# Query projection of the routing: 512 and 64 columns of tokens per product instead of 288 and 288

## The chip, the cores and the metric

The kernel runs on one core of one Trainium2 chip. The metric is device time in microseconds (us) of the whole launch; the median of three runs of the kernel before is 5859.01 us (5856.02 to 5861.28). One execution was profiled, and all rows below are from it.

## The reference

One step of a decoder layer over 576 tokens: 512 of a new sequence and 64 of eight sampled sequences (8 tokens each). After a mixing part (RWKV-7, retention, merge and output projection) comes PEER, a retrieval of single-neuron experts. The change lies in its first step, the queries:

```python
def peer(x, peer_wq, peer_keys, peer_u, peer_v):      # x: tokens x 2048
        q = (xb @ peer_wq).reshape(PEER_BLOCK, PEER_HEADS, 2, PEER_QDIM // 2)
        s = jnp.einsum('bhpd,hpnd->bhpn', q, peer_keys).astype(F32)
        sv, si = lax.top_k(s, PEER_TOPK)
```

There are 8 heads with 2 queries of 128 features each, so `peer_wq` is 2048 x 2048, and every query is scored against 128 keys. The 16 best scores of each side are combined, and the 16 best pairs name the experts of a token, whose values are weighted by a softmax and a GELU.

## The kernel before

Activations lie with the features on the 128 partitions and the tokens along the free dimension: a tile is 128 x 16 x 576 (16 chunks `c` of 128 features, T = 576 tokens). Each large product is made of float32 values split in two parts of the type fp32r: `high`, a rounded cast by ScalarE, and `low`, the rest, by VectorE (L140). A product in full precision is the sum of three: high weights by high activations, high weights by low activations, low weights by high activations. A PSUM bank holds 512 float32 columns, so 576 tokens need two; everywhere the kernel splits them in two halves of HT = 288.

`gates_stage` (from L1896) holds the routing, the first of the expert matrices and the gates. The engines run their own programs side by side and meet at semaphores. The part around the change is `route`, one call per head (8 turns; the first is unrolled, the others are a loop), and one turn serves the two queries x = 0, 1 of the head:

- SyncE loads the weights `w` of one query (1 MB), ScalarE casts them to `wh` (L2270), VectorE makes `wl` (L140).
- TensorE, `route(i, first_turn)`: for each x and each of the 16 chunks c six products of 288 columns, into the banks 2x (first half of the tokens) and 2x + 1 (second half). L2178 is high by high, L2179 high weights by low activations, L2182 low weights by high activations; L2178 and L2179 alternate over the two halves h, then L2182 follows for both. Before chunk 0 it waits for `wl` and for the copy that freed the banks. In the first turn, x = 1 runs three chunks behind x = 0 and each chunk waits for its low part (`n_low`), which VectorE is making at that time, in turns with the normalisation.
- ScalarE copies the finished query (576 columns out of two banks) to `qt` in one instruction (L2263) and signals `q0` or `q1`.
- TensorE multiplies `qt` with the keys (L2189, plain float32, five products per x, each recorded twice), after both projections of the turn; ScalarE copies the scores to `sc` (L2274, L2275), VectorE picks the 16 best (from L2416).

In the last turn ScalarE and VectorE prepare the first tile of the expert matrix `peer_u` instead of query weights; TensorE goes on with its products (L2135, L2136, L2139), which have the same pattern of 288 columns. The retention part earlier in the kernel has products with few columns: L1236 multiplies a 128 x 128 state with the 8 tokens of one sampled sequence. L1252 sums squares with a matrix of ones, 288 columns in plain float32. L2160 builds the gates later, plain float32, 128 columns. The final stages, with the most time, are the value products L2755 to L2757.

Of the kernel before, what the change touches and what calls it, by code (L numbers as in the profile page):

```python
# [28 lines left out]
P = 128  # L29
D = 2048  # L30
DC = D // P
# [3 lines left out]
T = TP + TS  # L35
HT = T // 2
# [67 lines left out]
def halves(ap):  # L104

    return ap.rearrange("p (a b) -> p a b", a=2)
# [1335 lines left out]
def out_stage(nc, K, a, m_high, m_low, x1):  # L1442

    m, bh = K.merged_into, K.ob_high
    with ExitStack() as ctx:
# [3 lines left out]
        def sem(name):  # L1449
            return ctx.enter_context(nc.semaphore("mo_" + name))  # L1450

        todo = list(range(K.gates_made, 2 * DC))
        G0 = 3
        PAIRED = (len(todo) - G0) // 2
        assert G0 + 2 * PAIRED == len(todo) and PAIRED % 2
        units = [(x, j) for x in "abo" for j in range(DC)]
        deep = {"a": PAIRS, "b": DC, "o": DC}
        weights = {"a": a["w_pa"], "b": a["w_pb"], "o": a["w_out"]}
        first = {x: units.index((x, 0)) for x in "abo"}
        KH, JOINS, PRODUCTS = DC // 2, 7, 7 * PAIRED  # L1460
        MADE, SPLIT = G0 + PRODUCTS, G0 - 1 + PRODUCTS
# [44 lines left out]
        first_in, second_in = quarter_in[0:2], quarter_in[2:4]  # L1506
        QUARTERS = [32 * ((PAIRED + 1) // 2), 32 * (PAIRED // 2)] * 2
        tok_high, tok_low = sem("tokens_high"), sem("tokens_low")
# [22 lines left out]
        def _(sp):  # L1531
# [9 lines left out]
            def load_part(p, n):  # L1541
                sp.dma_start(part_of(p, n), gate_weights(todo[G0 + 2 * p + n // 2])[:, KH * (n % 2):KH * (n % 2) + KH, :])\
                    .then_inc((first_in if n % 2 == 0 else second_in)[p % 2], 16)
# [33 lines left out]
            for n in (A11, A21, A12, A22):  # L1577
                load_part(1, n)
            for p in range(PAIRED):
                if p < PAIRED - 2:  # L1580
                    sp.wait_ge(summed_w, 4 * p + 3)
# [314 lines left out]
def gates_stage(nc, K, a, slots):  # L1896
# [4 lines left out]
    EARLY = 4 * NTT  # L1901
    MIDDLE = EARLY + 2 * NST
    PLAIN = MIDDLE + 4
    PAIRED = (ROWS - PLAIN) // 2
    KH = DC // 2
    slots_at = nc.sbuf_base - 4 * 3 * NTT * P
    x1, gain = K.normed_by
    with ExitStack() as ctx:
        def sem(name):
            return ctx.enter_context(nc.semaphore("ah_" + name))  # L1910
# [6 lines left out]
        def over(name, shape, place, dt=F32):  # L1917
            return nc.alloc_sbuf_tensor_at("ah_" + name, shape, dt, offset=place), place + 4 * int(np.prod(shape[1:]))
# [7 lines left out]
        wh, base = over("wh", [P, 2, DC, P], base, F32R)  # L1926
        wl, keys_at = over("wl", [P, 2, DC, P], base, F32R)
        keys, base = over("keys", [P, 2 * PH, NK], keys_at)
        qt, base = over("qt", [P, 2, T], base)
# [43 lines left out]
        assert tsum[2].manual_sbuf_range[0] <= hidden_at and hidden_at + 8 * R * T <= temps_at + 8 * DC * P  # L1973
        K.weighed_from = PLAIN

# [5 lines left out]
        a_s = Steps(sem("route_scalar"), ["q0", "w0", "q1", "w1", "s0", "s1"])  # L1981
# [28 lines left out]
        def raw(p, n):  # L2010
            return (u, u2)[p % 2][:, n // 2, KH * (n % 2):KH * (n % 2) + KH, :]
# [4 lines left out]
        def bank(j):  # L2016
            return K.ps[:, (j + 4) % 8, 0:HT]
# [19 lines left out]
        def _(sp):  # L2037
# [22 lines left out]
            def tile(t, s, more):  # L2060
                if more:
                    sp.wait_ge(lowered, t + 1)
                    sp.dma_start(u[:, s, :, :], a["peer_u"][t + 2]).then_inc(loaded[s], 16)
                sp.wait_ge(gelu, t + 3)
                sp.dma_start(K.h[t], hs[:, s, :]).then_inc(kept[s], 16)
# [8 lines left out]
            def part(p, n):  # L2074
                sp.dma_start(raw(p, n), a["peer_u"][PLAIN + 2 * p + n // 2, :, KH * (n % 2):KH * (n % 2) + KH, :])\
                    .then_inc((first_in if n % 2 == 0 else second_in)[p % 2], 16)

            def gates(p, s):
                sp.dma_start(gate[s][:, :].rearrange("p (s t) -> p s t", t=TC), K.gates[:, :, PLAIN + 2 * p + s, :])\
                    .then_inc(gate_in[s], 16)  # L2080

            def keep(p, s):
                sp.wait_ge(weighed, 2 * p + 2 - s)
                sp.dma_start(K.h[PLAIN + 2 * p + s], hs[:, s, :]).then_inc(kept[s], 16)

            tile(PLAIN - 3, 1, True)
            sp.wait_ge(lowered, PLAIN - 1)
# [39 lines left out]
        def _(pe):  # L2127
# [35 lines left out]
            def route(i, first_turn):  # L2163
                lag = 3 if first_turn else DC
                for step in range(DC + lag):
                    for x in range(2):
                        c = step - lag * x
                        if not 0 <= c < DC:
                            continue
                        z = K.ps[:, 2 * x:2 * x + 2, 0:HT]  # L2170
                        if c == 0:
                            pe.wait_ge(v_s.sem, v_s.of(i, f"w{x}", 1))
                            pe.wait_ge(a_s.sem, a_s.of(i, f"q{x}", 1))
                        if first_turn and x == 0:
                            pe.wait_ge(n_low, c + 1)
                        for h in range(2):
                            m = slice(HT * h, HT * h + HT)
                            pe.matmul(z[:, h, :], wh[:, x, c, :], K.hh[:, c, m], start=(c == 0), stop=False)  # L2178
                            pe.matmul(z[:, h, :], wh[:, x, c, :], K.hl[:, c, m], start=False, stop=False)  # L2179
                        for h in range(2):  # L2180
                            m = slice(HT * h, HT * h + HT)
                            last = pe.matmul(z[:, h, :], wl[:, x, c, :], K.hh[:, c, m], start=False, stop=(c == DC - 1))  # L2182
                        if c == DC - 1:
                            last.then_inc(pe_s.step(f"q{x}"), 1)
                for x in range(2):
                    pe.wait_ge(a_s.sem, a_s.of(i, f"q{x}"))
                    for n in range(NTT):
                        m = P if n < NTT - 1 else TS
                        last = pe.matmul(K.ps[0:m, 4 + 2 * x + n // 4, NK * (n % 4):NK * (n % 4) + NK],  # L2189
                                         qt[:, x, P * n:P * n + m], keys[:, 2 * i + x, :], start=True, stop=True)  # L2190
                    last.then_inc(pe_s.step(f"s{x}"), 1)

            for h in range(2):
                last = pe.matmul(K.ps[:, h, 0:HT], K.ones[:, :], K.ssq[:, h * HT:(h + 1) * HT], start=True, stop=True)
            last.then_inc(summed_n, 1)
            pe_s.ahead(pe)
            pe.wait_ge(keyed, 16)
            route(0, True)
            with pe.Fori(1, PH) as i:
                route(i, False)  # L2200
# [13 lines left out]
            for p in range(PAIRED):  # L2214
                for i, (name, (bh, bl)) in enumerate(order):
# [15 lines left out]
                    for c in range(KH):  # L2231
                        pe.matmul(bank(j), ph[:, c, :], bh[:, c, :], start=(c == 0), stop=False)  # L2232
                        pe.matmul(bank(j), ph[:, c, :], bl[:, c, :], start=False, stop=False)  # L2233
                        last = pe.matmul(bank(j), pl[:, c, :], bh[:, c, :], start=False, stop=(c == KH - 1))  # L2234
# [3 lines left out]
        def _(act):  # L2238
# [21 lines left out]
            def route(i, last):  # L2260
                for x in range(2):
                    act.wait_ge(pe_s.sem, pe_s.of(i, f"q{x}"))
                    act.copy(halves(qt[:, x, :]), K.ps[:, 2 * x:2 * x + 2, 0:HT]).then_inc(a_s.step(f"q{x}"), 1)  # L2263
                    if last:
                        act.wait_ge(loaded[x], 16)
                        act.copy(uh[:, x, :, :], u[:, x, :, :]).then_inc(split, 1)
                        act.drain().then_inc(a_s.step(f"w{x}"), 1)
                    else:
                        act.wait_ge(wt, 32 * i + 16 * x + 32)
                        act.copy(wh[:, x, :, :], w[:, :, :]).then_inc(a_s.step(f"w{x}"), 1)  # L2270
                for x in range(2):
                    act.wait_ge(pe_s.sem, pe_s.of(i, f"s{x}"))
                    act.wait_ge(v_s.sem, v_s.of(i, str(x), 1))
                    act.copy(sc[:, x, 0:4, :], K.ps[:, 4 + 2 * x, :].rearrange("p (n k) -> p n k", n=4))  # L2274
                    act.copy(sc[0:TS, x, 4, :], K.ps[0:TS, 5 + 2 * x, 0:NK]).then_inc(a_s.step(f"s{x}"), 1)  # L2275
            every_turn(act, PH, route)

            def turns16(t, s):
# [874 lines left out]
def build(nc, a):  # L3153
    K = Kit()
    with ExitStack() as ctx:
# [45 lines left out]
        with nc.sbuf_tensor("hn2_low", [P, DC, T], F32R) as K.hl:  # L3201
            with nc.sbuf_tensor("hn2", [P, DC, T], F32) as hn2:
                norm_stage(nc, K, "n2", x1, hn2, g2[:, 0, :], parts=(K.hh, K.hl))
            with nc.sbuf_tensor("slots", [P, 3, NTT * P], F32) as slots:
                with (nc.sbuf_tensor("top_v", [P, NTT, 2 * PH, TOPK], F32) as top_v,
                      nc.sbuf_tensor("top_i", [P, NTT, 2 * PH, TOPK], F32) as top_i):
                    route_stage(nc, K, a, top_v, top_i)
                    pick_stage(nc, K, a, top_v, top_i, slots)
                gates_stage(nc, K, a, slots)
            experts_stage(nc, K, a, x1)  # L3210
# [24 lines left out]
```

## Time and profile before

| | |
|---|---|
| median of three runs | 5859.01 us (5856.02 to 5861.28) |
| span of the profiled execution | 5850.3 us |
| TensorE matmuls busy | 5750.6 us (98%), 48619 records |
| TensorE weight loads busy | 5594.9 us (96%), 48619 records |
| VectorE / ScalarE / GpSimd busy | 3821.5 (65%) / 2286.9 (39%) / 490.7 us (8%) |
| granted TensorE clock, mean | 0.995 |
| first and last product of the query projection | start at 2510.1 and 2739.0 us |

The page gives no total time of the profiled execution beside its span. Busy is the time in which at least one record of the engine is open. A record of a matmul lasts from its start to its modelled end, and records overlap; the distance between two starts tells what a product costs in a stream, not its duration. A weight load (LDWEIGHTS, called PEld) has a record of its own and lies beside the products. The clock is a share of full speed: 1.00 is 2.4 GHz, 0.5 is 1.2 GHz.

### The profile page before, as it was taken

What the parts mean: (1) busy time and instruction counts of PE and PEld (TensorE: products, weight loads), DVE (VectorE), ACT (ScalarE), POOL (GpSimd) and SP (SyncE); (2) the same over time, 40 slices, a digit from 0 to 9 for tenths busy, and PEclk for the clock granted to TensorE, in tenths of its full rate; (3) what the DMA queues carried; (4) which work ended last, traced back from release to release, by engine and by line L of the source; (5) the groups of instructions that cost most, each with busy time, mean ns of one, the idle gap of its engine ahead of it and who ended that gap; (6) DMA issues with size and microseconds to landing.
All of it is one profiled execution on the core that took longest, in us unless ns stands there. A gap on an engine that the chain in (4) does not pass through costs nothing. (4 is left out here: it accounts for less than half of the span.)

```text
span 5850.3 us, 112850 instructions
## 1 busy us (share of the span) xinstructions
PE 5750.6 (98%) x48619; PEld 5594.9 (96%) x48619; DVE 3821.5 (65%) x4806; ACT 2286.9 (39%) x2840; POOL 490.7 (8%) x324
## 2 busy tenths in 40 slices
PE   8999999999999999989999999999999999999999
PEld 7888889999999999989999999999999999999998
DVE  5565653232357533267876687777778888889898
ACT  4333322222233322122234443333335556555655
POOL 1000000000000000000026651111110000000000
PEclk9999999999999999999999999999999999999999
DMA  3111113232223433221334445555554333335642
GB/s 103 45 44 47 43 55 126 88 110 88 107 98 126 155 125 138 90 97 69 107 117 160 160 158 150 149 148 146 150 149 168 130 120 110 141 119 144 176 125 85
DMA packets 374407, 682.04 MB, mean 117 GB/s; under 512 B 219616, under 2 KB 234976, under 8 KB 346464
## 3 DMA queue, kind: packets, MB, share of 16 engines
q1 hardware_dynamic: 366928, 656.81, 34.1%
q10 hardware_dynamic: 7056, 19.00, 0.8%
q8 instruction: 337, 5.52, 0.4%
q14 instruction: 86, 0.70, 0.0%
HBM read 562.37 MB, written 113.37 MB: 116 GB/s over the span
## 5 line engine op out<-in xcount | busy, mean ns | idle before, releaser
L2755 PE MATMUL ps<-va_h_high,va_v_high 128*128 128x288 f32 x3584 | 1056.2, 295 | 10.5 <-DVE va_h_low L140 7.6
L2757 PE MATMUL ps<-va_h_high,va_v_low 128*128 128x288 f32 x3584 | 1057.6, 295 | 0.0
L2756 PE MATMUL ps<-va_h_low,va_v_high 128*128 128x288 f32 x3584 | 1056.5, 295 | 0.0
L2755 PEld LDWEIGHTS ps<-va_h_high,va_v_high 128*128 128x128 f32 x3584 | 673.4, 188 | 11.3 <-DVE va_v_low L140 7.8
L2757 PEld LDWEIGHTS ps<-va_h_high,va_v_low 128*128 128x128 f32 x3584 | 673.3, 188 | 0.0
L2756 PEld LDWEIGHTS ps<-va_h_low,va_v_high 128*128 128x128 f32 x3584 | 673.3, 188 | 0.0
L140 DVE TENSOR_TENSOR ah_ul<-ah_u,ah_uh 128x1024 fp32r<-128x1024 f32 (+1 forms) x288 | 435.1, 1511 | 212.3 <-ACT ah_uh L2309 161.1
L140 DVE TENSOR_TENSOR rwkv_wl<-ret_w,rwkv_wh 128x2048 fp32r<-128x2048 f32 (+1 forms) x137 | 258.5, 1887 | 375.0 <-ACT rwkv_wh L1270 312.1
L1165 PE MATMUL ps<-rwkv_hn_high,rwkv_wh 128*128 128x288 f32 x1632 | 479.4, 309 | 0.6 <-PEq L225 0.6
L1166 PE MATMUL ps<-hn_low,rwkv_wh 128*128 128x288 f32 x1632 | 455.3, 294 | 0.0
L2135 PE MATMUL ps<-hn_high,ah_uh 128*128 128x288 f32 x1536 | 431.3, 297 | 4.9 <-DVE ah_ul L140 4.8
L2136 PE MATMUL ps<-hn_low,ah_uh 128*128 128x288 f32 x1536 | 425.9, 291 | 0.0
L2309 ACT CAST ah_uh<-ah_u 128x1024 fp32r<-128x1024 f32 x240 | 251.7, 1050 | 378.6 <-PE ps L2234 370.8
L2233 PE MATMUL ps<-hn_low,ah_uh 128*128 128x288 f32 x1280 | 378.8, 296 | 0.0
L2234 PE MATMUL ps<-hn_high,ah_ul 128*128 128x288 f32 x1280 | 378.2, 295 | 0.0
L2232 PE MATMUL ps<-hn_high,ah_uh 128*128 128x288 f32 x1280 | 375.5, 293 | 0.4 <-DVE ah_ul L140 0.4
L1169 PE MATMUL ps<-rwkv_hn_high,rwkv_wl 128*128 128x288 f32 x1632 | 347.8, 294 | 0.0
L2364 POOL TENSOR_TENSOR ah_rows<-ah_hot,slots 128x512 f32<-128x512 f32 x144 | 283.4, 1993 | 658.5 <-DVE ah_hot L2497 658.5
L2139 PE MATMUL ps<-hn_high,ah_ul 128*128 128x288 f32 x1536 | 326.5, 294 | 0.0
L140 DVE TENSOR_TENSOR va_v_low<-va_v,va_v_high 128x1024 fp32r<-128x1024 f32 x256 | 301.9, 1220 | 35.7 <-ACT va_v_high L2796 32.8
L1165 PEld LDWEIGHTS ps<-rwkv_hn_high,rwkv_wh 128*128 128x128 f32 x1632 | 307.8, 189 | 13.6 <-issue 11.4
L642 PE MATMUL ps<-rwkv_hn_high,rwkv_wh 128*128 128x288 f32 (+1 forms) x992 | 301.8, 320 | 17.1 <-DVE hn_low L140 9.4
(493 smaller groups left out, 14853.7 us busy)
## 6 DMA issues: line engine op xcount, KB each, us to landing
va_v<-peer_v SPq DMA_DIRECT2D x96, 1024.0 KB, 5.4
ah_u<-peer_u SPq DMA_DIRECT2D x160, 512.0 KB, 6.5
ah_u<-peer_u SPq DMA_DIRECT2D x48, 1024.0 KB, 5.2
ret_w<-w_ret SPq DMA_DIRECT2D x46, 1024.0 KB, 4.8
h_kept<-ah_h SPq DMA_DIRECT2D x128, 288.0 KB, 2.3
gates<-ah_stage SPq DMA_DIRECT2D x12, 3072.0 KB, 9.6
ah_hidden<-h_kept SPq DMA_DIRECT2D x60, 576.0 KB, 5.0
ah_v<-peer_v SPq DMA_DIRECT2D x30, 1024.0 KB, 4.9
```

The lines of the kernel that those rows point to most:

```text
L140: return dve.tensor_tensor(out, whole, high.bitcast(F32), ALU.subtract)
L1165: pe.matmul(z[:, h, :], w, K.high[:, c, t], start=(c == 0), stop=False)
L1166: pe.matmul(z[:, h, :], w, K.low[:, c, t], start=False, stop=False)
L1169: last = pe.matmul(z[:, h, :], v, K.high[:, c, t], start=False, stop=(c == DC - 1))
L2135: pe.matmul(Z[s][:, x, :], uh[:, s, c, :], K.hh[:, c, m], start=(c == 0), stop=False)
L2136: pe.matmul(Z[s][:, x, :], uh[:, s, c, :], K.hl[:, c, m], start=False, stop=False)
L2232: pe.matmul(bank(j), ph[:, c, :], bh[:, c, :], start=(c == 0), stop=False)
L2233: pe.matmul(bank(j), ph[:, c, :], bl[:, c, :], start=False, stop=False)
L2234: last = pe.matmul(bank(j), pl[:, c, :], bh[:, c, :], start=False, stop=(c == KH - 1))
L2755: pe.matmul(z, ah[:, r, f], th[:, q, r, :], start=begin, stop=False, skip_group_check=True)
L2756: pe.matmul(z, ah[:, r, f], tl[:, q, r, :], start=False, stop=False, skip_group_check=True)
L2757: done = pe.matmul(z, al[:, r, f], th[:, q, r, :], start=False, stop=r == R - 1, skip_group_check=True)
```

## The change

The first product of each kind covers the tokens 0 to 511 (one whole bank), the second the tokens 512 to 575. All three products of one width now follow one another. The banks stay 2x and 2x + 1, now filled with 512 and 64 columns, and ScalarE's copy to `qt` becomes two, 512 and 64 columns, with the signal on the second. The other stages keep 288 and 288.

```diff
     PLAIN = MIDDLE + 4
+    WIDE = 4 * P
...
-                        z = K.ps[:, 2 * x:2 * x + 2, 0:HT]
+                        z = (K.ps[:, 2 * x, 0:WIDE], K.ps[:, 2 * x + 1, 0:T - WIDE])
                         if c == 0:
                             pe.wait_ge(v_s.sem, v_s.of(i, f"w{x}", 1))
                             pe.wait_ge(a_s.sem, a_s.of(i, f"q{x}", 1))
                         if first_turn and x == 0:
                             pe.wait_ge(n_low, c + 1)
-                        for h in range(2):
-                            m = slice(HT * h, HT * h + HT)
-                            pe.matmul(z[:, h, :], wh[:, x, c, :], K.hh[:, c, m], start=(c == 0), stop=False)
-                            pe.matmul(z[:, h, :], wh[:, x, c, :], K.hl[:, c, m], start=False, stop=False)
-                        for h in range(2):
-                            m = slice(HT * h, HT * h + HT)
-                            last = pe.matmul(z[:, h, :], wl[:, x, c, :], K.hh[:, c, m], start=False, stop=(c == DC - 1))
+                        for h, m in enumerate((slice(0, WIDE), slice(WIDE, T))):
+                            pe.matmul(z[h], wh[:, x, c, :], K.hh[:, c, m], start=(c == 0), stop=False)
+                            pe.matmul(z[h], wh[:, x, c, :], K.hl[:, c, m], start=False, stop=False)
+                            last = pe.matmul(z[h], wl[:, x, c, :], K.hh[:, c, m], start=False, stop=(c == DC - 1))
...
-                    act.copy(halves(qt[:, x, :]), K.ps[:, 2 * x:2 * x + 2, 0:HT]).then_inc(a_s.step(f"q{x}"), 1)
+                    act.copy(qt[:, x, 0:WIDE], K.ps[:, 2 * x, 0:WIDE])
+                    act.copy(qt[:, x, WIDE:T], K.ps[:, 2 * x + 1, 0:T - WIDE]).then_inc(a_s.step(f"q{x}"), 1)
```

## Rows read from the trace of the kernel before

**Rows 1.** The page: the span, and each engine's busy time, share and instructions.
```profile
span 5850.3 us, 112850 instructions
PE 5750.6 (98%) x48619; PEld 5594.9 (96%) x48619; DVE 3821.5 (65%) x4806; ACT 2286.9 (39%) x2840; POOL 490.7 (8%) x324
```
**Rows 2.** Stretch of routing: length, busy us (records) by engine, clock, DMA share, GB/s.
```profile
2519.00:2739.00 220.00, 220.00 (x1640) 215.91 (x1639) 139.80 (x622) 51.59 (x67) 0.00 (x0) 1.00 0.20 72
```
**Rows 3.** Waits, 2540 to 2740 us: us in total, times, longest.
```profile
ACT ah_qt L2263 <- PE ps L2182: 144.2, 15, 12.0
DVE ah_wl L140 <- ACT ah_wh L2270: 60.6, 8, 8.7
...
PEld ps L2189 <- issue: 1.2, 7, 0.2
PEld ps L2178 <- issue: 1.2, 7, 0.2
```
**Rows 4.** Line L2178: duration ns min/median/max, first and last start; the others have 512 too.
```profile
L2178 PE MATMUL ps<-hn_high,ah_wh x512: 295/297/578, 2510.1 to 2738.6; 128*128 128x288 f32 x171
```
**Rows 5.** Timeline of TensorE at full clock: start us, us, line; first product of units.
```profile
2543.39 0.29 PE L2178 MATMUL ps<-hn_high,ah_wh 128*128 128x288 f32 x1
...
2549.78 0.29 PE L2178 MATMUL ps<-hn_high,ah_wh 128*128 128x288 f32 x1
```
**Rows 6.** Timeline of the first turn, products (PE) and weight loads (PEld).
```profile
2511.66 0.44 PE L2178 MATMUL ps<-hn_high,ah_wh 128*128 128x288 f32 x1
...
2513.10 0.44 PE L2178 MATMUL ps<-hn_high,ah_wh 128*128 128x288 f32 x1
...
2516.39 0.40 PE L2178 MATMUL ps<-hn_high,ah_wh 128*128 128x288 f32 x1 [1.65 <-DVE hn_low L140]
...
2510.05 0.29 PEld L2178 LDWEIGHTS ps<-hn_high,ah_wh 128*128 128x128 f32 x1 [9.67 <-issue]
2510.22 0.33 PEld L2179 LDWEIGHTS ps<-hn_low,ah_wh 128*128 128x128 f32 x1
...
2511.66 0.33 PEld L2179 LDWEIGHTS ps<-hn_low,ah_wh 128*128 128x128 f32 x1
2511.91 0.33 PEld L2178 LDWEIGHTS ps<-hn_high,ah_wh 128*128 128x128 f32 x1
```
**Rows 7.** Products of 8 columns: the timeline, and durations of their loads.
```profile
974.29 1.06 PE L1236 MATMUL ps<-ret_qd,ret_r 128*128 128x8 f32 x8
...
974.29 0.97 PEld L1236 LDWEIGHTS ps<-ret_qd,ret_r 128*128 128x128 f32 x8
...
L1236 PEld LDWEIGHTS ps<-ret_qd,ret_r x256: 186/192/192, 974.3 to 1661.8; 128*128 128x128 f32 x128
```
**Rows 8.** Timeline of weight loads where a run of fp32r products starts.
```profile
2741.94 0.19 PEld L2135 LDWEIGHTS ps<-hn_high,ah_uh 128*128 128x128 f32 x1 [0.17 <-issue]
...
2742.05 0.19 PEld L2136 LDWEIGHTS ps<-hn_low,ah_uh 128*128 128x128 f32 x1
...
2742.18 0.19 PEld L2135 LDWEIGHTS ps<-hn_high,ah_uh 128*128 128x128 f32 x1
```
**Rows 9.** Plain float32 products of 288 columns: timeline and durations.
```profile
1000.89 1.86 PE L1252 MATMUL ps<-ret_o,ones 128*128 128x288 f32 x7
...
L1252 PE MATMUL ps<-ret_o,ones x8: 403/406/406, 1000.9 to 1002.6; 128*128 128x288 f32 x8
```
**Rows 10.** ScalarE's copies, 2540 to 2740 us, grouped: busy us, mean ns.
```profile
L2263 ACT COPY ah_qt<-ps 128x576 f32<-128x576 f32 x15 | 9.6, 641 | 144.2 <-PE ps L2182 144.2
L2274 ACT COPY ah_sc<-ps 128x512 f32<-128x512 f32 x14 | 8.2, 584 | 0.0
...
L2275 ACT COPY ah_sc<-ps 64x128 f32<-64x128 f32 x14 | 3.7, 262 | 0.0
```
**Rows 11.** Timeline at the end of the last turn.
```profile
2739.34 0.64 ACT L2263 COPY ah_qt<-ps 128x576 f32<-128x576 f32 x1 [10.35 <-PE ps L2182]
...
2740.49 1.28 PEld L2189 LDWEIGHTS ps<-ah_keys,ah_qt 128*128 128x128 f32 x10 [0.17 <-issue]
```
**Rows 12.** Stretch of the gates stage, columns as in rows 2.
```profile
3020.00:3400.00 380.00, 378.11 (x3048) 377.93 (x3047) 251.36 (x151) 174.11 (x170) 249.79 (x128) 1.00 0.41 157
```

## The prediction

> **What bounds the kernel now.** I read the page first: TensorE is busy for 98% of the span [rows 1], so time on it is time of the kernel unless a stage waits. Next the stretches: from 2519 to 2739 us, nearly the whole routing, TensorE is busy for 220.00 of 220.00 us at full clock, while VectorE works 139.80 and ScalarE 51.59 us [rows 2]. Then the waits there: ScalarE waited 144.2 us for the last product of a projection and VectorE 60.6 us for ScalarE, the weight loads of the keys and of the projection idled 1.2 us each, on "issue" [rows 3]. So TensorE sets the pace, and the others have room. The end time is that of the projection's products, one after another.
>
> Each of L2178, L2179 and L2182 has 512 products of 288 columns, 1536 in all, one record each with one weight load each [rows 4]. That is 256 units (a unit is one chunk c of one x) of six products. The timeline gives their price by starts: eight units from 2543.39 to 2549.78 us are 6.39 us, 799 ns a unit, 133 ns a product [rows 5]. The 295 to 300 ns of a record are latency, not price; products overlap. At the half clock (1.2 GHz) a unit takes 1.44 us, 2511.66 to 2513.10, 240 ns a product [rows 6], which is 0.833 ns a column and nothing more. At the full clock (2.4 GHz) the same columns would need 120 ns, so 13 ns of the 133 are an excess.
>
> **What the change does to a unit.** Before: six products of 288 columns. After: three of 512 and three of 64. The columns are the same 1728, and so is the count of products and weight loads. Nothing is saved; the question is whether short and long products cost as much in sum as equal ones. They do only if a product's price is columns plus a constant.
>
> *The 64-column product.* The nearest rows are the 8-column products of the retention (L1236), with the same 128x128 weights: eight weight loads go by in 0.97 us, the last of them 0.19 long, so (0.97 - 0.19)/7 = 111 ns from one to the next, though eight columns need only 3 to 7 ns [rows 7]. The weight load is what they pay for. Those are plain float32 weights; that this kind (fp32r) loads at the same rate shows where a run of them starts: the first load of L2135 begins at 2741.94, the next at 2742.05, 110 ns later, and only from the third on is it the pace of the products, 130 ns [rows 8]. That only one load runs ahead shows at the half clock: there a load needs no more than 170 ns (2510.05 to 2510.22), yet later loads start 250 ns apart, each with a product: load and product at 2511.66 both [rows 6]. So a load takes about 110 ns at the full clock, and the next begins when the product before it has started. A product's price is then the greater of its own columns and the load that follows it. Today 120 ns of columns just cover 110 ns of load. With 64 columns, 27 ns, the load is bare: 111 ns. The bounds: 133 ns if the 133 of today is in truth the pace of this kind's loads, and 40 ns (27 + 13) if loads can hide elsewhere. I take 111, as the row with short products has it.
>
> The two loads 110 ns apart are of this very kind [rows 8]. Against that stands a rule of the Trainium skill (TensorE: Matmul & The Clock Gate, "Weight-path perf modes — Fast Weight Load (FWL) and DoubleRow"): a full 128-column weight of a type other than FP32 is loaded over four buses at once, and so faster. Were fp32r such a type, the short products would hide their loads and a unit would stay near 799 ns; by the row it goes to about 1020. The row decides, and it shows no fast load.
>
> *The 512-column product.* 512 x 0.4167 = 213.3 ns of columns, which cover the load. To it comes the excess. It is 2 ns in the float32 products of 288 columns, where seven take 1.86 us with the last 0.406 long: (1.86 - 0.406)/6 = 242 ns against 240 [rows 9]. It is 13 ns in this projection; if that is a fixed sum per product the price is 226.7, if it grows with the columns (133.3/288 per column) 237. Bounds 216 and 237; I take 229, nearer to the fixed sum, since the same single load lies beside each product.
>
> *A unit.* 3 x 229 + 3 x 111 = 1020 ns, against 799: +221. From below 3 x 216 + 3 x 111 = 981 (+182), from above 3 x 237 + 3 x 133 = 1110 (+311).
>
> *How many units pay.* In the first turn the units wait for VectorE's low parts of the chunks: after three units TensorE stood idle 1.65 us, until 2516.39 [rows 6]. These three run at the half clock. There a long product takes 512 x 0.833 = 427 ns and a short one, by its load, 170, so a unit takes 1.79 instead of 1.44 us; three cost 1.05 us more, which the wait takes up. Without that cover it would be those 1.05 us. From there on TensorE is never idle for more than an issue. So 253 units pay: 253 x 0.221 = 56 us.
>
> *The copy of the queries.* One ScalarE copy of 576 columns, 642 ns, becomes two. The 512-column copy out of PSUM takes 584 ns by L2274, and 64 columns at most the 262 ns that 64 partitions of 128 columns take in L2275 [rows 10]: 0.85 us together, 0.2 more. The copy of x = 1 starts at 2739.34, and the weight loads of the scores that read it start at 2740.49, after those of x = 0 [rows 11]. With 0.85 us it ends at 2740.19. What hides it is the scores of x = 0, so nothing. Without that cover it would be 0.2 x 8 = 1.6 us. The semaphore is on the second copy, and behind it on ScalarE stands only the next weight cast, whose consumers gain 3.5 us a projection.
>
> *What else moves.* The order of products within a chunk changes (wl now stands third, and once more at the end); both halves of the weights are waited for before the chunk, so no wait is added. The other engines get 7 us more a turn, which nobody needs. After the routing the stages are bound by TensorE again [rows 1], so the delay is passed on whole. The clock: units have more idle cells than before, 1728 columns in 1020 ns instead of in 799. In the stretch from 3020 to 3400 us, where float32 products of 128 columns with their own loads run amid the 288-column ones, the granted clock stays 1.00 [rows 12]; I take no loss.
>
> **The sum.** +56 us on the profiled execution, whose span is 5850.3 us. The page gives no total of that execution beside it; the median of the three runs, 5859.01, is 8.7 us above, and I put that down to what lies around the span and leave it unchanged. 5859 + 56 = 5915 us. With the bounds of a unit the likeliest case holds +46 (5905) to +79 (5938).
>
> **Rivals.**
>
> 1. Not slower: the loads stay hidden. A unit has 6 x 110 = 660 ns of loads and 720 ns of columns; if two loads could pass under one 512-column product, or if a load of this kind took less than 40 ns, all would be covered. The sum is then 720 + 6 x 13 = 799, no change: 5859. For it: TensorE's loads do overlap its products today. Against it: the loads at the half clock, which start with the product before though they could start earlier [rows 6], and the 110 ns of rows 8. 3 in 100.
>
> 2. Faster. As 1, and the excess of 13 ns belongs to a 288-column product alone, whose columns barely cover the load: with 2 ns on each product a unit is 720 + 12 = 732 ns, 67 less, x 253 = -17 us: 5842. It decides where a load plus its handover is longer than the columns (133 against 120), and has that price only if the short products' loads vanish under the long ones. For it: at the half clock, where the columns take 240 ns, the excess is nil [rows 6]. Against it: the 111 ns of the short products [rows 7]. The Trainium skill speaks for it in TensorE: Matmul & The Clock Gate, "Back-to-back issue gap", where a gap is N/2.4 plus 2.5 ns, and about 60 cycles for up to 64 columns; a unit would be 3 x 216 + 3 x 25 = 723 ns, an estimate from that page, and the rows of short products (111 ns) don't agree with it. 3 in 100.
>
> 3. Much slower: products of this kind with so few columns are run like plain float32, in two passes with a load each, as the keys' and the 8-column products are recorded (two records per product). A short product then costs 222 ns, a unit 3 x 229 + 3 x 222 = 1353, +554 x 253 = +140 us: 5999. For it: nothing in this trace has fewer than 288 columns of the kind. Against it: nothing either, but one pass is all that is recorded now. 6 in 100.
>
> 4. The clock falls. If the thinner stream lets the clock drop to its lower level for a part of the turn, a unit there costs 1.79 us instead of 1.02; for a tenth of the units that is 25 x 0.77 = 19 us more, 5934. Against it rows 12. 4 in 100.
>
> **Chances.** 84 for the forecast, 3, 3, 6 and 4 for the rivals. A measurement of this kernel tells a change from none at about 0.2%, 12 us. Slower by more: 84 + 6 + 4 = 94. Same: 3. Faster: rival 2, 3. The range is 5905 to 5932 (+46 to +73): it leaves out the rivals (16) and the end of the forecast's own case where both upper bounds meet (a product of 512 at 237 and a load at 133), together about 2 in 10.
>
> **What would show it.** In the changed kernel's trace the weight loads that follow a 64-column product start 110 ns apart and those beside 512 columns about 229 (the sum of three of each 1.02 us); a unit's six records stay six. TensorE's routing stage ends 56 us later, with no new waits; the copy of x = 1 ends before the second scores. If the short products' loads stand closer than 100 ns, the forecast is wrong on the load; if there are nine or more records a unit, rival 3 holds; if the granted clock is below 1 between 2519 us and the end of the routing, rival 4.

## The result, and the profile after

The changed kernel takes 5925.71 us in the median of four runs (5918.14 to 5930.28), the kernel before 5860.15 us in four (5856.02 to 5863.24). The ratio is 1.0107, with a 95% interval of 1.0095 to 1.0119: it is slower by 66 us. The profiled execution took 5930.28 us, 1.8 us more than its span.

The first lines of the page, after. They answer to [rows 1]:
```profile
span 5928.5 us, 112866 instructions
PE 5830.8 (98%) x48619; PEld 5639.7 (95%) x48619; DVE 3821.4 (64%) x4806; ACT 2286.6 (39%) x2856; POOL 490.6 (8%) x324
```
TensorE has exactly as many records as before, and is busy 80 us longer. ScalarE has 16 instructions more, the second copies. VectorE's and ScalarE's busy time have not moved. So it is the same work with a higher price, on one engine.

Line L2178 after (duration ns min/median/max, first and last start; the three lines of the projection have 512 products each), which answers to [rows 4]:
```profile
L2178 PE MATMUL ps<-hn_high,ah_wh x512: 193/370/794, 2522.9 to 2816.9; 128*128 128x512 f32 x86, 128*128 128x64 f32 x85
```
One record per product, short or long: there is no second pass.

The timeline of TensorE after: the routing's first product, the end of its first wait, one unit fifteen units before another, and the first product of the stage behind the routing. They answer to [rows 5, 6, 8]:
```profile
2522.93 0.77 PE L2178 MATMUL ps<-hn_high,ah_wh 128*128 128x512 f32 x1 [8.87 <-DVE hn_low L140]
...
2529.24 0.79 PE L2178 MATMUL ps<-hn_high,ah_wh 128*128 128x512 f32 x1 [0.36 <-DVE hn_low L140]
...
2605.24 0.48 PE L2178 MATMUL ps<-hn_high,ah_wh 128*128 128x512 f32 x1
...
2620.74 0.48 PE L2178 MATMUL ps<-hn_high,ah_wh 128*128 128x512 f32 x1
...
2819.99 0.40 PE L2136 MATMUL ps<-hn_high,ah_uh 128*128 128x288 f32 x1
```
Fifteen units take 15.50 us, 1.033 us each, against 0.799. The two spans are now cut at these marks. Up to the first product of the projection: 2510.09 before, 2522.93 after, +12.8 us. From there to the first product behind the routing (2741.94 before): 231.9 and 297.1, +65.2. Behind it: 3108.4 and 3108.5, nothing. The 12.8 us ahead of the routing lie in stages that the change doesn't touch, and are chance of the execution: in three profiles of the changed kernel the projection starts at 2522.9, 2511.6 and 2521.3, in two of the kernel before at 2510.1 and 2517.5. The granted clock accounts for it. One stretch of the retention part, in the columns of [rows 2], first before, then after (the third number from the end is the clock):
```profile
1075.00:1088.00 13.00, 13.00 (x90) 11.68 (x90) 3.79 (x3) 3.89 (x4) 0.00 (x0) 1.00 0.24 82
```
```profile
1075.00:1088.00 13.00, 13.00 (x56) 12.61 (x56) 2.29 (x1) 3.88 (x4) 0.00 (x0) 0.50 0.21 81
```
Ahead of the routing such stretches at half the clock add up to 32 us before and 59 us after, and half of the 27 us between them is 13. So the profiled spans differ by 78 us, the medians by 66, and the time from the first product of the projection to the first product behind it is the cleaner measure; I call it the routing below.

Where the price is, the weight loads of one unit show (start us, us, PEld):
```profile
2605.22 0.19 PEld L2178 LDWEIGHTS ps<-hn_high,ah_wh 128*128 128x128 f32 x1
2605.33 0.19 PEld L2179 LDWEIGHTS ps<-hn_low,ah_wh 128*128 128x128 f32 x1
2605.56 0.19 PEld L2180 LDWEIGHTS ps<-hn_high,ah_wl 128*128 128x128 f32 x1
2605.80 0.19 PEld L2178 LDWEIGHTS ps<-hn_high,ah_wh 128*128 128x128 f32 x1
2606.03 0.19 PEld L2179 LDWEIGHTS ps<-hn_low,ah_wh 128*128 128x128 f32 x1
2606.14 0.19 PEld L2180 LDWEIGHTS ps<-hn_high,ah_wl 128*128 128x128 f32 x1
2606.25 0.19 PEld L2178 LDWEIGHTS ps<-hn_high,ah_wh 128*128 128x128 f32 x1
```
A load starts with the product before it. From 2605.33 to 2606.03 three loads lie beside three long products, 0.70 us or 234 ns each. From 2606.03 on the products are short and the next loads are 110 ns apart. Both numbers repeat in every unit at the full clock.

The starts of the products themselves mislead here. The same unit:
```profile
2605.24 0.48 PE L2178 MATMUL ps<-hn_high,ah_wh 128*128 128x512 f32 x1
2605.56 0.39 PE L2179 MATMUL ps<-hn_low,ah_wh 128*128 128x512 f32 x1
...
2606.03 0.19 PE L2178 MATMUL ps<-hn_high,ah_wh 128*128 128x64 f32 x1
2606.05 0.28 PE L2179 MATMUL ps<-hn_low,ah_wh 128*128 128x64 f32 x1
```
The first long product seems to cost 0.32 us and the first short one 0.02. A record can begin while its own weights are still being loaded: that of the first long product begins 0.02 us after its load, which takes 0.11. So where widths alternate, the distance between products that stand at the same place in their units is the price of the units between, and the distance between neighbours isn't a price; the loads show how it divides.

The waits from 2540 to 2819 us, which answer to [rows 3]:
```profile
ACT ah_qt L2261 <- PE ps L2180: 222.8, 16, 18.2
DVE ah_wl L140 <- ACT ah_wh L2269: 121.1, 13, 19.4
...
PEld ps L2187 <- issue: 1.4, 8, 0.2
PEld ps L2178 <- issue: 1.2, 7, 0.2
```
TensorE waits for no other engine in this stretch, as before; ScalarE and VectorE wait longer, since they get 7 us more a turn. The copy at the end of the last turn, which answers to [rows 10, 11]:
```profile
2817.31 0.58 ACT L2261 COPY ah_qt<-ps 128x512 f32<-128x512 f32 x1 [14.04 <-PE ps L2180]
2817.79 0.22 ACT L2262 COPY ah_qt<-ps 128x64 f32<-128x64 f32 x1
...
2818.54 1.28 PEld L2187 LDWEIGHTS ps<-ah_keys,ah_qt 128*128 128x128 f32 x10 [0.17 <-issue]
```
It is over at 2818.01, half a us before the loads that need it.

And the clock. Three stretches after, in the columns of [rows 2]; the third number from the end is the granted clock:
```profile
2523.00:2542.00 19.00, 18.64 (x57) 15.70 (x58) 19.00 (x26) 9.35 (x14) 0.00 (x0) 0.50 0.15 56
2543.00:2560.00 17.00, 17.00 (x101) 14.79 (x99) 1.50 (x3) 0.21 (x1) 0.00 (x0) 1.00 0.00 1
2560.00:2817.00 257.00, 257.00 (x1518) 222.53 (x1516) 127.12 (x603) 46.51 (x73) 0.00 (x0) 1.00 0.17 61
```
For 19 us after the first product TensorE ran at half its clock (1.2 GHz); before, it was back by the end of the first wait, 6 us in. At the half clock a unit takes 1.92 us, and seven units are more than before at this price: 7 x 0.89 = 6.2 us. The rest of the 65.2 is the unit at full clock, 253 x 0.234 = 59.2.

### The profile page after: what moved, and what is told of

Read it like the earlier page. It is cut to its first block and busy times, and to the rows that moved or that the text cites. A ratio compares the mean times of both kernels' runs of the same rounds, so it can differ in the third digit from the quotient of the medians.

```text
span 5928.5 us, 112866 instructions
## 1 busy us (share of the span) xinstructions
PE 5830.8 (98%) x48619; PEld 5639.7 (95%) x48619; DVE 3821.4 (64%) x4806; ACT 2286.6 (39%) x2856; POOL 490.6 (8%) x324
```

## The experiments

The load theory: a product costs the greater of its own columns and the load of the weights behind it, 110 ns for 128 columns of weights. All runs were compared with the kernel before on the same chip.

**e1_order: the order alone.**
```diff
                             pe.matmul(z[:, h, :], wh[:, x, c, :], K.hl[:, c, m], start=False, stop=False)
-                        for h in range(2):
-                            m = slice(HT * h, HT * h + HT)
                             last = pe.matmul(z[:, h, :], wl[:, x, c, :], K.hh[:, c, m], start=False, stop=(c == DC - 1))
```


> The order of the change alone: 288 and 288 columns as before, but the three products of one half follow one another (high x high, high x low, low x high). Load theory (the price of a product is the greater of its columns and the 110 ns weight load behind it): no short product, so a unit stays at 0.80 us and the time within 0.2% of before. Rival, the order itself costs (another bank after every third product, the low weights twice in the middle of the stream): a unit of up to 1.03 us, +60 us.

Ratio 1.0004 (0.9994 to 1.0015). Two starts of the same product, 15 units apart, in this kernel's timeline:
```profile
2610.41 0.30 PE L2178 MATMUL ps<-hn_high,ah_wh 128*128 128x288 f32 x1
...
2622.50 0.30 PE L2178 MATMUL ps<-hn_high,ah_wh 128*128 128x288 f32 x1
```
12.09 us, 806 ns a unit; the order costs 7 ns a unit at most, 2 us in all. The change is not slow by its order.

**e2_alternate: long and short by turns.**
```diff
-                        for h, m in enumerate((slice(0, WIDE), slice(WIDE, T))):
-                            ...
+                        for part, (ww, tok) in enumerate(((wh, K.hh), (wh, K.hl), (wl, K.hh))):
+                            for h, m in enumerate((slice(0, WIDE), slice(WIDE, T))):
+                                last = pe.matmul(z[h], ww[:, x, c, :], tok[:, c, m], start=(c == 0 and part == 0),
+                                                 stop=(c == DC - 1 and part == 2))
```


> 512 and 64 columns, but alternating: each long product is followed by the short one of the same kind. Load theory with one load ahead: three long products at 234 ns, three short ones at 110 ns, a unit of 1.03 us as in the changed kernel, +60 to +66 us over before. Rival, loads share the time of their neighbours (two loads of 110 ns fit under one long product of 213 ns, which consecutive short products prevented): 720 ns of columns and small sums, a unit of about 0.80 us, no change to before.

Ratio 1.0114 (1.0099 to 1.013). Fifteen units in its timeline (each row is a long product with the short one behind it):
```profile
2602.07 0.50 PE L2179 MATMUL ps<-hn_high,ah_wh 128*128 128x512 f32 x2
...
2617.47 0.50 PE L2179 MATMUL ps<-hn_high,ah_wh 128*128 128x512 f32 x2
```
15.40 us, 1.027 us a unit. Its weight loads, each row a pair:
```profile
2602.05 0.30 PEld L2179 LDWEIGHTS ps<-hn_high,ah_wh 128*128 128x128 f32 x2
2602.39 0.30 PEld L2179 LDWEIGHTS ps<-hn_low,ah_wh 128*128 128x128 f32 x2
```
The second load of a pair, 0.19 long, starts 0.11 us after the first (0.30 - 0.19), the next pair 0.23 us after that. So beside each long product some 120 ns pass in which no load starts, and the short product behind it gains nothing from that. This is the run that tells a load that is hidden only by the product just before it from loads that share the time of all their neighbours: rivals 1 and 2 of the prediction fall here.

**e3_halfw: narrower weights in the short products.**
```diff
+                            f = P if h == 0 else 64
-                            pe.matmul(z[h], wh[:, x, c, :], K.hh[:, c, m], start=(c == 0), stop=False)
+                            pe.matmul(z[h][0:f], wh[:, x, c, 0:f], K.hh[:, c, m], start=(c == 0), stop=False)
...
```


> Leaves out half of the features in the 64-column products: their weights are 128x64 instead of 128x128; the 512-column products and the order are as in the changed kernel. Load theory (a load costs by the columns of the weights, 64 columns 55 ns): after the last long product the load is hidden, two short products are followed by a load of 55 ns, one by a full load of 110: 3 x 234 + 55 + 55 + 110 = 0.92 us a unit, some 28 us less than the changed kernel. Rival, a short product of this kind has a floor of its own of 110 ns: a unit stays at 1.03 us.

5889.3 us, ratio 1.0053 (1.0037 to 1.0068). The routing takes 263.8 us, 27 less than the changed kernel's where its clock recovers early (290.8, below), and 28 were expected; the 263.8 hold some 1.5 us from a short return to the half clock (below). Its weight loads:
```profile
2605.37 0.14 PEld L2179 LDWEIGHTS ps<-hn_high,ah_wh 128*64 128x64 f32 x1
2605.60 0.14 PEld L2180 LDWEIGHTS ps<-hn_low,ah_wh 128*64 128x64 f32 x1
2605.66 0.14 PEld L2181 LDWEIGHTS ps<-hn_high,ah_wl 128*64 128x64 f32 x1
2605.72 0.19 PEld L2179 LDWEIGHTS ps<-hn_high,ah_wh 128*128 128x128 f32 x1
2605.83 0.19 PEld L2180 LDWEIGHTS ps<-hn_low,ah_wh 128*128 128x128 f32 x1
```
The products have the same 64 columns of tokens, but where the weights behind them are 64 wide, the distance is 60 ns instead of 110 (2605.60 to 2605.66, and the same to 2605.72; over all units 55 and 59); where they are 128 wide, it is 110 as before. It is the load that a short product pays for, and it goes by the width of the weights. The last long product lies beside a narrow load (2605.37 to 2605.60) and still takes 230 ns, so the excess of the long ones over their columns doesn't go by the width of the load beside them. A long product with no load beside it is in none of these runs.

**e4_w384 and e7_w448: the width.**
```diff
-    WIDE = 4 * P
+    WIDE = 384
```
(448 in e7_w448.)

> 384 and 192 columns. Load theory: 192 columns are 80 ns and still short of the load (110 ns); 384 columns at the 0.457 ns a column of the changed kernel are 176 ns: 3 x 176 + 3 x 110 = 0.86 us a unit, +59 ns x 253 = +15 us, and a few us more if the clock stays low longer at the start. Excess as a fixed sum of 21 ns a product: 3 x 181 + 3 x 110 = 0.87 us, +19 us. Rival, any product narrower than 256 columns falls to a slower mode: the same +60 us or more as with 64 columns.

> 448 and 128 columns. 128 columns are 53 ns, again less than a load: the short products cost 110 ns as with 64 and 192 columns. The long ones by the line through 288, 384 and 512 columns (133.3, 175, 234 ns) are 205 ns: 3 x 205 + 3 x 110 = 0.945 us a unit, +146 ns x 253 = +37 us. If the price of the long product had a step instead of a line, 448 would lie off it; if the short ones paid by their columns, a unit would be 0.80 us.

384 and 192: 5875.5 us, ratio 1.0028 (1.0018 to 1.0037). 448 and 128: 5897.98 us, ratio 1.0062 (1.0043 to 1.0081). The timelines, 13 units of e4_w384:
```profile
2599.96 0.36 PE L2178 MATMUL ps<-hn_high,ah_wh 128*128 128x384 f32 x1
...
2611.10 0.36 PE L2178 MATMUL ps<-hn_high,ah_wh 128*128 128x384 f32 x1
```
and 15 units of e7_w448:
```profile
2599.84 0.42 PE L2178 MATMUL ps<-hn_high,ah_wh 128*128 128x448 f32 x1
...
2614.04 0.42 PE L2178 MATMUL ps<-hn_high,ah_wh 128*128 128x448 f32 x1
```
0.857 and 0.947 us a unit. The weight loads beside the short products of e4_w384:
```profile
2600.51 0.19 PEld L2179 LDWEIGHTS ps<-hn_low,ah_wh 128*128 128x128 f32 x1
2600.62 0.19 PEld L2180 LDWEIGHTS ps<-hn_high,ah_wl 128*128 128x128 f32 x1
2600.73 0.19 PEld L2178 LDWEIGHTS ps<-hn_high,ah_wh 128*128 128x128 f32 x1
```
They are 110 ns apart with 192 columns too, and in e7_w448 with 128. With three loads at 110 ns off, a long product costs (857 - 330)/3 = 176 ns at 384 columns and (947 - 330)/3 = 206 at 448, beside 133 at 288 and 234 at 512. These four lie on a line, about 4 ns plus 0.448 ns a column, to within 2 ns; no step shows. Both ratios are those of the load theory (+15 and +37 us forecast, +16 and +36 by the ratios). The ratio of e4_w384, +11 to +22 us, doesn't tell it from the fixed excess with its +19; the unit does, 0.857 against 0.87.

**e8_tail8: eight columns instead of 64.**
```diff
-                        z = (K.ps[:, 2 * x, 0:WIDE], K.ps[:, 2 * x + 1, 0:T - WIDE])
+                        z = (K.ps[:, 2 * x, 0:WIDE], K.ps[:, 2 * x + 1, 0:8])
...
-                        for h, m in enumerate((slice(0, WIDE), slice(WIDE, T))):
+                        for h, m in enumerate((slice(0, WIDE), slice(WIDE, WIDE + 8))):
```


> Leaves out 56 of the 64 columns of the short products (8 columns are left), so their columns are 3 ns instead of 27. Load theory: the short products still cost 110 ns and a unit stays at 1.03 us. Rival, a short product pays its columns plus some 80 ns: 24 ns less each, 0.96 us a unit, 18 us less than the changed kernel.

Two starts of the same product, eleven units apart, in its timeline:
```profile
2611.25 0.48 PE L2178 MATMUL ps<-hn_high,ah_wh 128*128 128x512 f32 x1
...
2622.62 0.48 PE L2178 MATMUL ps<-hn_high,ah_wh 128*128 128x512 f32 x1
```
They are 11.37 us apart, 1.034 us a unit: seven eighths of the short columns are gone and nothing is saved. 56 columns of tokens were free beside the load. The one run took 5941.12 us, 11 more than the profiled one of the changed kernel: 6.5 of them in its routing of 303.6 us, whose half clock lasted longer still (below), the rest behind it, where the profiles range from 3108.4 to 3113.6 us.

**e5_first_turn and e6_later_turns: which turns.** The width is chosen by turn, ScalarE's copy likewise:
```diff
+                        wide = WIDE if first_turn else HT
-                        z = (K.ps[:, 2 * x, 0:WIDE], K.ps[:, 2 * x + 1, 0:T - WIDE])
+                        z = (K.ps[:, 2 * x, 0:wide], K.ps[:, 2 * x + 1, 0:T - wide])
```
(`not first_turn` in e6_later_turns.)

> 512 and 64 columns in the first turn alone, 288 and 288 in the other seven (ScalarE's copy in two parts everywhere). In the profile of the changed kernel the half clock lasted until 2542.5 us, seven units longer than the first wait; before it ended with the wait. Theory that the change itself does that (long and short products on a cold clock): +6.7 us from 29 units at +0.231 us, and +6 to +7 us from the longer half clock, +13 us in all, with the low clock seen past the first wait in the profile. Rival, the stretch is chance of a run: the clock is back at the first wait, +7 us.

> The complement: 288 and 288 in the first turn, 512 and 64 in the seven others. By the load theory 224 units at +0.234 us are +52 us. If the long half clock at the start belongs to the change, this kernel doesn't show it and lies 13 us under the changed kernel; if it is chance, 7 us under.

The first turn alone: ratio 1.0018 (1.0008 to 1.0029), +5 to +17 us; routing 246.5 us, +14.7. The later turns alone: ratio 1.0083 (1.0069 to 1.0096), +40 to +56 us; routing 285.5 us, +53.7, where 224 x 0.234 = 52.4. The later turns behave as the sum has it. Whether this kernel lies 13 or 7 us under the changed one, the times don't tell: the ratios differ by 0.0024, 14 us, with about 10 us of uncertainty. The first costs 29 x 0.234 = 6.8 us at least; its profile shows 8 us more, the long half clock. The timed interval holds both 7 and 13.

**e9 to e12: the half clock again.** The changed kernel twice, the alternating order and the kernel before once more, one profiled run each and no new edit: 5915.63, 5924.8, 5919.35 and 5865.6 us.

> The changed kernel once more, for the length of the half clock at the start of the routing. If it belongs to this order of products (three long, three short, on a cold clock), TensorE stays at 1.2 GHz for some 20 us after the routing's first product, the routing takes 297 us. If it is chance, the clock is back after 5 us and the routing takes 290 us.

> The same as the run before it: 20 us at the half clock after the first product, routing 297 us, if the order of products does it; 5 us and 290 us in one of the two, if it is chance.

> The alternating order once more. Its profile had the clock back 5 us after the first product and a routing of 288.4 us. If alternating long and short products keeps the cold stretch short, that repeats; if it was chance, a longer stretch may show here too.

> The kernel before once more: half clock for 5 us after the first product, with the first wait, and a routing of 231.9 us, under both theories; a longer stretch here would speak for chance.

The routing took 290.8 and 290.8 us in the changed kernel, 294.0 with alternating order (288.4 in its first profile) and 233.4 in the kernel before. One stretch of 10 us each, from 8 us after the routing's first product on (12 in the kernel before), in this order: the second and the third profile of the changed kernel, the alternating order, the kernel before; the clock is again the third number from the end.
```profile
2520.00:2530.00 10.00, 10.00 (x60) 8.71 (x59) 10.00 (x15) 4.93 (x8) 0.00 (x0) 1.00 0.01 2
```
```profile
2529.00:2539.00 10.00, 10.00 (x61) 8.76 (x60) 10.00 (x15) 4.72 (x7) 0.00 (x0) 1.00 0.01 2
```
```profile
2518.00:2528.00 10.00, 10.00 (x33) 8.45 (x33) 10.00 (x15) 4.71 (x7) 0.00 (x0) 0.50 0.01 2
```
```profile
2529.00:2539.00 10.00, 10.00 (x78) 10.00 (x77) 10.00 (x15) 4.43 (x7) 0.00 (x0) 1.00 0.00 0
```
The stretch of the kernel before is the later one because its clock had been back and had fallen again in between:
```profile
2525.10:2528.30 3.20, 3.20 (x16) 3.20 (x15) 3.20 (x6) 1.42 (x3) 0.00 (x0) 0.50 0.02 5
```
That return to the half clock lasted 3.4 us and is the 1.5 us by which its routing is longer than the 231.9. e6_later_turns and e3_halfw have one of the same length; against this run the later turns alone are +52.2 us, where the sum says 52.4.

The half clock is neither a fixed part of the change nor tied to its order of products. The changed kernel had it long once in three profiles, the alternating order once in two, the first turn alone in its one. In e8_tail8, from 7 us after its first product:
```profile
2529.50:2556.70 27.20, 27.20 (x87) 23.03 (x86) 14.50 (x21) 6.67 (x10) 0.00 (x0) 0.50 0.00 1
```
It had gone back to the half clock after a short recovery and stayed there for 27 us, while TensorE was never idle. Of the eight profiles with 64 or 8 columns in the first turn four have a long stretch, of the four with 288 and 288 there (before twice, e1_order, e6_later_turns) none. With 384 columns it ended 5.5 us after the first product, with 448 after 9.9. Whether the change makes it likelier, so few profiles can't say, and what decides in a run stays open.

**The timed runs at equal clock.** The mean granted clock of every execution is on record, and it explains most of the spread of the times. Of the 38 executions of the kernel before that ran beside the experiments the 3 with a mean of 0.991 have a median span of 5870.9 us, the 5 with 0.992 have 5864.1, the 9 with 0.993 have 5862.8 and the 18 with 0.994 have 5856.2. Held against those of the same clock, whatever the chip, the four executions of the changed kernel (0.991, 0.992, 0.992, 0.994) are longer by 57.6, 59.7, 59.9 and 60.2 us, where the units alone give 59.2. The twelve of e5_first_turn lie 6 to 11 us above, where its 29 units give 6.8. So the longer units are there in the timed runs too, and what the medians show beyond them goes with the clock. Over the 28 executions with 64 or 8 columns in the first turn the mean clock is 0.9924, over 55 with 288 there 0.9930; that is twice its standard error and some 4 us, a hint that the change costs clock as well, and no more than that.

No version among these beats the kernel before. By the line of prices, an estimate between the widths measured, three products of N and three of 576 - N columns cost the same sum as long as both are over about 240 columns, where 0.448 N + 4 reaches the load; below that the short one stops getting cheaper. 288 and 288 is inside.

## Why the prediction was right

- *The 64-column product*, 111 ns: the starts of the loads show 110, at 64, 128 and 192 columns and at 8. The reason given, one load ahead and no more, held under e2_alternate and e3_halfw. The row that it was read from carries less than I made of it: the load at the half clock takes 213 ns and not 170 (see the first turn, below), so loads 240 to 250 ns apart were 30 ns from their own pace and not 80. The fast load of the Trainium skill's rule (TensorE: Matmul & The Clock Gate, "Weight-path perf modes — Fast Weight Load (FWL) and DoubleRow") didn't appear: e3_halfw shows a load that goes by the columns of the weights, 60 ns for 64 and 110 for 128.
- *The 512-column product*, 229 ns: 234 measured. This is the term that was mis-sized. I put it nearer to a fixed excess (226.7) than to one that grows with the columns (237), for the reason that the same single load lies beside each. e3_halfw shows that halving the load beside it changes nothing, and e4_w384 and e7_w448 that the excess grows. Three long products a unit make +15 ns, 253 units +4 us. The lower bound of 216 had no ground: the 242 ns of the plain float32 products were held against 240, which is 288 columns at the half clock, while their stretch ran at the full one. They show that this kind costs 0.84 ns a column there, and nothing of the excess of fp32r.
- *The unit*, 1020 ns: 1033, the short products exact, the long ones as above. Six records a unit, so rival 3 is out. (Rival 1 adds up to 798 ns, not 799, which changes nothing.)
- *The first turn.* The three cold units were taken up by the wait, as said: 1.65 us of idle time before, 0.36 after. Their price was too low, 1.79 against 1.92 us: I read the load at the half clock from the first one, 170 ns, and in the stream it takes 213 (2536.45, 2536.66, 2536.87 and 2537.09 in the timeline after). It cost nothing there.
- *253 units.* In two of three profiles that was the whole: 290.8 us of routing, +58.9 with 253 x 0.234 = 59.2. In the profiled one seven of them ran at the half clock, rival 4 in small, +6 us. By the prediction's own sign, a granted clock below 1 after 2519 us, rival 4 held there. It was given 4 in 100 and treated as another case; it came on top of the forecast in one profile of three. [rows 12], the ground for taking no loss, say nothing of the clock right behind an idle wait.
- *The copies, the other engines, the stages behind*: nothing, as said. The two copies took 0.70 us (2817.31 to 2818.01) and not 0.85, since the second starts before the first has ended.

The forecast was +56 us, and the routing of the changed kernel is longer by 59 where the clock recovers at once; the long products explain the difference. That the medians show 66 is the granted clock in the rest: at equal clock the timed executions differ by 58 to 60. Those 7 us are in no term of the sum. That 5926 still lies within the range is owed to a margin above the forecast that was made for dearer products and not for the clock, and in that part it is luck: another 7 us of it would have put the time outside, with the mechanism as right as now. How much of the 7 lies in the routing and how much ahead of it, these runs don't tell. The 8.7 us between the span and the median before, which I put around the span, were mostly that spread: after, an execution is 1.8 us longer than its span.

## What to carry to other kernels

With six products and six weight loads either way, splitting the columns unevenly can at best cost the same: each product pays the greater of its columns and the load behind it, and what a long neighbour has to spare is not handed on. Read the price of a short product from the distance between weight loads, not from the durations of records: 8 columns and 192 cost the same here. An even split of the token range, both parts wider than the load, is the safe one. And compare executions at equal granted clock: it moved the kernel before by up to 15 us between medians, as much as the smallest of these effects.

## What the runs showed of the hardware

- At the full clock a column of an fp32r product costs 0.448 ns (133, 176, 206 and 234 ns at 288, 384, 448 and 512 columns), 8% over the 0.417 of 2.4 GHz. At the half clock it costs 0.833 ns, with no excess (427 ns at 512 columns, 240 at 288), and the width of the weights loaded beside it makes no difference in e3_halfw (427 ns beside 64 and beside 128). What the excess is stays open. The Trainium skill (TensorE: Matmul & The Clock Gate, "Back-to-back issue gap") gives, for isolated products at the full clock, a fixed 2.5 ns each; the runs show, for fp32r products with a load each, 13 to 21, growing with the columns.
- The weight load follows TensorE's clock: 110 ns for 128 columns at the full one, 213 at the half. At the half clock the first one after an idle wait took only 170, and so it isn't one to take a price from.
- After the idle wait ahead of the routing the half clock lasted 5 us in one execution of the changed kernel, 6 us in another and 20 us in a third, and in e8_tail8 it came back for 27 us while the engine was busy without a gap.
